# First FFN's convolution: gate kept with tokens on partitions, shifted by DMAs, only the product transposed

## The chip, the core and the metric

One core of a Trainium2 chip runs the whole program in one launch. The metric is the device time of one execution in microseconds; the figure before is the median of three.

## What is computed

A transformer block and a second layer of another kind run over 256 tokens of width 2048, in float32. Of the first block only its feed-forward network (FFN, hidden width 5632) matters here:

```python
def causal_dwconv(a, w, b):
    """a: (B,S,F); w: (CONV_WIDTH,F); y[t] = sum_j w[j] a[t-(CONV_WIDTH-1)+j] + b."""
    ...
h = modulate(rms_norm(x, g_ffn[l]), sh2, sc2)
a = causal_dwconv(h @ w_gate[l], conv_w[l], conv_b[l])
y = (jax.nn.silu(a) * (h @ w_up[l])) @ w_down[l]
```

`CONV_WIDTH` is 3: each hidden feature of token t takes the gate of tokens t, t-1 and t-2, with a weight for each and a bias. The second layer's FFN is the same without the convolution.

## The kernel before

Every product of the program is made the same way. A weight slab of 4x128 rows by 512 columns (1 MB) comes by DMA into one of four `raw` slots. Each half of it is split in two float32r parts: ScalarE (ACT) rounds it into `whi` (L955), VectorE (DVE) subtracts and writes `wlo` (L1489). TensorE (PE) then runs 12 matmuls of 512 columns for the half (L444 to L446): two feature tiles, two blocks of 128 tokens, three terms each. There are four places for halves (`RING = 4`), so ACT may split half idx once PE has used half idx - 4, and SyncE (SP) reloads a slot once DVE has split both of its halves (`slab`, L259). Each engine walks the halves in one fixed order; whatever else it does is hooked behind the split of some half: `body` runs `split(idx)`, then the hooks of idx (L958, L1508). A step that waits on an engine therefore holds up all later splits of that engine.

An FFN works in 11 blocks j of 512 hidden features: 8 halves of gate, 8 of up, 8 of down. The phases are a prologue (F1p: gate and up of block 0, 16 halves), a loop of 9 passes (F1: gate of block it+1, down of block it, up of block it+1, 24 halves) and an end (F1e: gate and up of block 10, 16 halves, and the last down products, 16 halves). The names of the second FFN begin with F2.

The gate and up products leave PE with tokens on partitions (`lin`, PSUM); ACT drains the rows of tokens 0 to 127 (hook 11 for gate), DVE those of 128 to 255, into `gbuf` and `ubuf`. Down needs features on partitions. In the first FFN the convolution also works there:

- PE transposes `gbuf` after half 9 of a phase: `turn_gate` (L744), 8 transposes (L751); ACT copies them into `gpad` (L1245, hook 13).
- DVE convolves along the free dimension with weights as per-partition columns: `conv` (L1918), 4 `tensor_scalar` (L1925) and 8 `scalar_tensor_tensor` (L1930) of 128x256, at hooks 18 and 20 of a loop pass, 14 and 16 of F1p and F1e.
- ACT takes the sigmoid (L1251), DVE multiplies (`activate`, L1937): `cacc` is silu(a).
- PE transposes `ubuf` (`turn_up`, L731, 8 transposes, L740), at half 1 of the next pass; at half 17 for the last block. DVE multiplies with `cacc` into `hidf` (L1906), ACT rounds that into `hid_hi` (L1235), DVE makes `hid_lo` (L1910).

The second FFN has no convolution. There the product is made ahead of the transpose: GpSimd (POOL) multiplies the first 128 tokens of `ubuf` by `cacc` (L2308) and DVE the others on the way out of PSUM (L1945), and one `turn_up` a pass is all that PE transposes.

The 44 columns each of the three convolution weights and of the bias come in as rows at the start: four of the 14 small loads of `small_loads` (L279), which precede the modulation weights on SP's queue; the PE transposes them into columns (L504). `gfin` (1 MB, a row spread over all partitions) and `alr_raw` are loaded in the prologue (L390, L391).

## Time and profile before

| | us |
|---|---|
| median of 3 runs | 2743.21 (2741.9 to 2744.04) |
| the profiled execution, its own time | 2745.08 |
| its span, first to last instruction | 2743.3 |
| PE busy | 2656.0 (97%) |
| DVE / ACT / POOL busy | 1781.1 / 1291.8 / 228.0 |
| granted TensorE clock, mean | 0.994 |

The profiled execution lies 1.9 us over the median, and its span 1.8 us under its own time. An engine's busy share is an average over the program; which engine sets the time is read from the chain that ended last and from the waits in the stretch that is changed.

### The profile page before, as it was taken

What the parts mean: (1) busy time and instruction counts of PE and PEld (TensorE: products, weight loads), DVE (VectorE), ACT (ScalarE), POOL (GpSimd) and SP (SyncE); (2) the same over time, 40 slices, a digit from 0 to 9 for tenths busy, and PEclk for the clock granted to TensorE, in tenths of its full rate; (3) what the DMA queues carried; (4) which work ended last, traced back from release to release, by engine and by line L of the source; (5) the groups of instructions that cost most, each with busy time, mean ns of one, the idle gap of its engine ahead of it and who ended that gap; (6) DMA issues with size and microseconds to landing.
All of it is one profiled execution on the core that took longest, in us unless ns stands there. A gap on an engine that the chain in (4) does not pass through costs nothing.

```text
span 2743.3 us, 33296 instructions
## 1 busy us (share of the span) xinstructions
PE 2656.0 (97%) x12195; PEld 2185.9 (80%) x12195; DVE 1781.1 (65%) x1988; ACT 1291.8 (47%) x1546; POOL 228.0 (8%) x162
## 2 busy tenths in 40 slices
PE   1999999999998999999999999999999999999999
PEld 0787888788886888888888887887888888888887
DVE  6967776778776666666666854666655555555554
ACT  1435554445435444444444464556454444444443
POOL 0000000000010000000000210031001111111110
PEclk9999999999999999999999999999999999999999
DMA  9978776667866666666665455544555555555553
GB/s 373 380 250 287 273 254 216 237 229 253 312 227 213 216 203 208 207 207 208 204 207 186 170 168 190 183 133 138 169 184 192 191 188 194 183 193 190 189 194 138
DMA packets 273312, 585.46 MB, mean 213 GB/s; under 512 B 14577, under 2 KB 17037, under 8 KB 272325
## 3 DMA queue, kind: packets, MB, share of 16 engines
q1 hardware_dynamic: 273220, 584.23, 62.3%
q8 instruction: 59, 0.97, 0.1%
q14 instruction: 33, 0.26, 0.0%
HBM read 582.01 MB, written 2.11 MB: 213 GB/s over the span
## 4 chain that ended last, share of the span: by engine, by line
PE 89%; DMA 5%; DVE 4%; issue 1%; ACT 1%; SPq 1%; DVEq 0%; ACTq 0%
PE lin L444 28%; PE lin L446 27%; PE lin L445 27%; DMA sb_raw<-in_w_in_dram 2%; DMA sb_ada<-in_w_ada_dram 2%; DVE sb_wlo L1489 1%; DVE sb_acc L1608 1%; PE aux L740 1%; PE aux L474 1%; ACT sb_whi L955 1%; PE aux L904 1%; DMA sb_raw<-in_w_gate_dram 1%; DVE sb_ada_first L1506 0%; PE aux L751 0%; PE aux L489 0%
## 5 line engine op out<-in xcount | busy, mean ns | idle before, releaser
L1489 DVE TENSOR_TENSOR sb_wlo<-sb_raw,sb_whi 128x1024 fp32r<-128x1024 f32 x896 | 1102.5, 1235 | 840.1 <-ACT sb_whi L955 837.5
L955 ACT ACTIVATE sb_whi<-sb_raw 128x1024 fp32r<-128x1024 f32 x896 | 946.1, 1059 | 1278.3 <-PE lin L446 1158.2
L444 PE MATMUL lin<-sb_whi,sb_act_hi 128*128 128x512 f32 x2720 | 1080.8, 397 | 7.1 <-DVE sb_wlo L1489 4.5
L446 PE MATMUL lin<-sb_whi,sb_act_lo 128*128 128x512 f32 x2720 | 1061.9, 390 | 0.0
L445 PE MATMUL lin<-sb_wlo,sb_act_hi 128*128 128x512 f32 x2720 | 1060.5, 390 | 0.0
L444 PEld LDWEIGHTS lin<-sb_whi,sb_act_hi 128*128 128x128 f32 x2720 | 511.8, 188 | 118.9 <-issue 12.1
L446 PEld LDWEIGHTS lin<-sb_whi,sb_act_lo 128*128 128x128 f32 x2720 | 511.5, 188 | 109.0
L445 PEld LDWEIGHTS lin<-sb_wlo,sb_act_hi 128*128 128x128 f32 x2720 | 512.3, 188 | 104.1 <-issue 2.2
L444 PE MATMUL lin<-sb_whi,sb_hid_hi 128*128 128x512 f32 x704 | 275.2, 391 | 0.0
L446 PE MATMUL lin<-sb_whi,sb_hid_lo 128*128 128x512 f32 x704 | 274.1, 389 | 0.0
L445 PE MATMUL lin<-sb_wlo,sb_hid_hi 128*128 128x512 f32 x704 | 273.9, 389 | 0.0
L446 PEld LDWEIGHTS lin<-sb_whi,sb_hid_lo 128*128 128x128 f32 x704 | 132.1, 188 | 27.5
L445 PEld LDWEIGHTS lin<-sb_wlo,sb_hid_hi 128*128 128x128 f32 x704 | 132.2, 188 | 27.0
L444 PEld LDWEIGHTS lin<-sb_whi,sb_hid_hi 128*128 128x128 f32 x704 | 132.2, 188 | 27.0
L1506 DVE SCALAR_TENSOR_TENSOR sb_ada_acc<-sb_ada_in,sb_small,sb_ada_acc 128x1024 f32<-128x1024 f32 x90 | 116.0, 1289 | 0.7 <-DVE sb_u_lo L1559 0.6
L2302 POOL TENSOR_TENSOR sb_yacc<-sb_yacc,sb_dstage 128x512 f32<-128x512 f32 x36 | 55.7, 1548 | 587.2 <-ACT sb_dstage L969 587.2
L2302 POOL TENSOR_TENSOR sb_x<-sb_x,sb_dstage 128x512 f32<-128x512 f32 x36 | 63.6, 1768 | 336.2 <-ACT sb_dstage L969 336.2
L2281 POOL TENSOR_TENSOR sb_y<-sb_y,sb_gt_row 128x512 f32<-128x512 f32 x4 | 6.3, 1574 | 818.1 <-DVE sb_gt_row L1865 764.9
L1608 DVE SCALAR_TENSOR_TENSOR sb_acc<-sb_ada,sb_small,sb_acc 128x3072 f32<-128x3072 f32 x14 | 47.8, 3417 | 10.3 <-DMA sb_ada<-in_w_ada_dram 9.8
L1930 DVE SCALAR_TENSOR_TENSOR sb_cacc<-sb_gpad,sb_par,sb_cacc 128x256 f32<-128x256 f32 x88 | 48.1, 588 | 5.7 <-DVE sb_cacc L1930 1.4
L2308 POOL TENSOR_TENSOR sb_ubuf<-sb_ubuf,sb_cacc 128x512 f32<-128x512 f32 x11 | 18.1, 1646 | 401.1 <-ACT sb_ubuf L969 401.1
L444 PE MATMUL lin<-sb_whi,sb_u_hi 128*128 128x512 f32 x128 | 50.4, 394 | 0.0
(334 smaller groups left out, 1684.2 us busy)
## 6 DMA issues: line engine op xcount, KB each, us to landing
sb_raw<-in_w_in_dram SPq DMA_DIRECT2D x88, 1024.0 KB, 7.5
sb_raw<-in_ffn_w_gu_dram SPq DMA_DIRECT2D x88, 1024.0 KB, 5.0
sb_ada_in<-in_w_ada_dram SPq DMA_DIRECT2D x128, 512.0 KB, 4.0
sb_raw<-in_gla_w_in_dram SPq DMA_DIRECT2D x48, 1024.0 KB, 5.1
sb_raw<-in_w_gate_dram SPq DMA_DIRECT2D x44, 1024.0 KB, 5.2
sb_raw<-in_w_up_dram SPq DMA_DIRECT2D x44, 1024.0 KB, 5.2
sb_raw<-in_w_down_dram SPq DMA_DIRECT2D x44, 1024.0 KB, 5.5
sb_raw<-in_ffn_w_down_dram SPq DMA_DIRECT2D x44, 1024.0 KB, 5.0
```

The source lines that it names most:

```text
L444: pe.matmul(o, h, whi[:, w], start=first and q == 0, stop=False)
L445: pe.matmul(o, h, wlo[:, w], start=False, stop=False)
L446: m = pe.matmul(o, l, whi[:, w], start=False, stop=last and q == 1)
L474: m = pe.transpose(aux[n % 4][:, q * S + tb * P:q * S + (tb + 1) * P], src[:, tb, (2 * g + q) * P:(2 * g + q + 1) * P], ident)
L740: m = pe.transpose(aux[f // 2][:, f % 2 * S + tb * P:f % 2 * S + (tb + 1) * P], src[:, tb, f * P:(f + 1) * P], ident)
L904: m = pe.matmul(bank[:, tb * GC:(tb + 1) * GC], keys[:, c], queries, start=e == 0, stop=e == 1)
L955: act.activation(whi[:, idx % RING * HALF:(idx % RING + 1) * HALF], raw[:, idx // 2 % RING, idx % 2 * HALF:(idx % 2 + 1) * HALF], ACT.Copy ...
L1489: dve.tensor_tensor(wlo[:, c], raw[:, idx // 2 % RING, idx % 2 * HALF:(idx % 2 + 1) * HALF], whi[:, c].bitcast(fp32), ALU.subtract).then_i ...
L1506: dve.scalar_tensor_tensor(acc[:, c], ada_in[:, half, :], cact[:, ds(kt, 1)], acc[:, c], ALU.mult, ALU.add).then_inc(sem("ada_sum"), 1)
L1608: m = dve.scalar_tensor_tensor(acc, new, cact[:, kt:kt + 1], acc, ALU.mult, ALU.add)
L1930: m = dve.scalar_tensor_tensor(cacc[:, f, :], gpad[:, f, 2 - k:2 - k + S], col(w, f), cacc[:, f, :], ALU.mult, ALU.add)
L2302: pool.tensor_tensor(y[:, 0, s], y[:, 0, s], dstage[:, c % 2, :], ALU.add).then_inc(sem("dstage_free"), 1)
```

## The change

The gate stays with tokens on partitions. Two more tiles, `gprev[0]` and `gprev[1]`, hold it one and two tokens late: after the gate's drains, ACT issues four DMAs from `gbuf` (hook 12): for d of 1 and 2, one of 128-d partitions with 4 KB each and one of d partitions with 2 KB each (the tokens that cross from the first block of 128 to the second). The weights and the bias of a block are rows of 512, spread over all partitions by four DMAs of SP (`conv_rows`, 256 KB each) into `crow`, where `gfin` was; `gfin` is loaded later, behind the fourth slab of the last down products. DVE's convolution is 6 `tensor_tensor` of 128x1024 in three parts, at hooks 16, 18 and 20 of a loop pass and 14, 15 and 16 of F1p and F1e; part 0 waits for `crow` alone, part 1 for all four shifting DMAs. `turn_gate`, `gate_pad`, `hidf` and four of the small loads at the start go. From there on the block follows the second FFN: POOL and DVE multiply `ubuf` by `cacc`, PE transposes the product, ACT rounds it out of PSUM and DVE subtracts. The sigmoid and the activation of F1p and F1e move from hook 18 to 17.

```diff
-    gpad = at("gpad", [P, 4, S + 2], ARENA + 32 * KB)
+    gprev = [at(f"gprev{n}", [P, TB, NB], ARENA + (32, 45)[n] * KB) for n in range(2)]
+    crow = at("crow", [P, 4, NB], CONST + 10 * KB + 512)
     cacc = at("cacc", [P, 4, S], ARENA + 37 * KB)
     csig = at("csig", [P, 4, S], ARENA + 41 * KB)
-    hidf = at("hidf", [P, 4, S], ARENA + 45 * KB)
...
-            (1, 0, rows(A["b_ada"][0, 3 * D:5 * D])), (1, 32, rows(A["conv_b"][0])), (1, 76, rows(A["conv_w"][0, 0])),
-            (2, 0, rows(A["conv_w"][0, 1])), (2, 44, rows(A["conv_w"][0, 2])), (2, 88, rows(A["gla_b_a_2"][0])),
-            (2, 96, rows(A["g_final"])), (2, 112, rows(A["gla_g_norm_2"][0])),
+            (1, 0, rows(A["b_ada"][0, 3 * D:5 * D])),
+            (2, 0, rows(A["gla_b_a_2"][0])), (2, 8, rows(A["g_final"])), (2, 24, rows(A["gla_g_norm_2"][0])),
...
+            def conv_rows(j):
+
+                if not (isinstance(j, int) and j == 0):
+                    sp.wait_ge(sem("conv_made"), 6 * j)
+                for k in range(4):
+                    src = A["conv_w"][0, k:k + 1, :] if k < 3 else A["conv_b"][0:1, :]
+                    sp.dma_start(crow[:, k, :], src[:, ds(j * NB, NB)].to_broadcast([P, NB])).then_inc(sem("crow_in"), 16)
+
...
-                sp.dma_start(gfin[:], A["g_final"].rearrange("(a n) -> a n", a=1).to_broadcast([P, D])).then_inc(sem("late_in"), 16)
+                conv_rows(0)
...
                 gate_up(it, name, 24, 0, it + 1, w_g, g0)
                 if n == 0:
+                    conv_rows(it + 1)
                     for half in range(2):
                         ada_chunk(110 + 2 * it + half, 7 + it, half)
...
             gate_up(0, name + "e", 32, 0, FB - 1, w_g, g0)
+            if n == 0:
+                conv_rows(FB - 1)
             gate_up(0, name + "e", 32, 4, FB - 1, w_u, u0)
             for s, (c, b) in enumerate(TAIL):
                 j = FB - 2 + b
                 slab(0, name + "e", 32, 8 + s, w_d[:, 4 * j:4 * j + 4, c * NB:(c + 1) * NB])
+                if n == 0 and s == 3:
+                    sp.wait_ge(sem("conv_made"), 6 * FB)
+                    sp.dma_start(gfin[:], A["g_final"].rearrange("(a n) -> a n", a=1).to_broadcast([P, D])).then_inc(sem("late_in"), 16)
...
-                pe.wait_ge(free0 if n == 0 else sem("up_mul"), g if n == 0 else j + 1)
+                pe.wait_ge(sem("up_mul"), base + j + 1)
...
-            def turn_gate(j):
-                g = G0[name + "p"] + (3 if isinstance(j, int) and j == 0 else 6 * j - 1)
-                pe.wait_ge(free0, g)
-                pe.wait_ge(free1, g)
-                pe.wait_ge(sem("gpad_made"), j)
-                for f in range(4):
-                    for tb in range(TB):
-                        m = pe.transpose(aux[2 + f // 2][:, f % 2 * S + tb * P:f % 2 * S + (tb + 1) * P],
-                                         gbuf[:, tb, f * P:(f + 1) * P], ident)
-                m.then_inc(sem("gate_T"), 1)
...
                 if idx == 5 and n == 0:
-                    pe.wait_ge(sem("gpad_made"), FB - 1)
                     pe.wait_ge(sem("hid_made"), FB - 1)
                     ada_rows(3)
-                if idx == 9 and n == 0:
-                    pe.wait_ge(sem("gt_made"), 2)
-                    turn_gate(FB - 1)
                 if idx == 17:
+                    if n == 0:
+                        pe.wait_ge(sem("gt_made"), 2)
                     turn_up(FB - 1)
                 if idx == 24 and n == 0:
-                    pe.wait_ge(sem("gpad_made"), FB)
+                    pe.wait_ge(sem("hid_made"), FB)
...
             def hid_high(j, to=hid_hi):
 
-                if n == 0:
-                    act.wait_ge(sem("hidf_made"), j + 1)
-                    act.activation(to[:], hidf[:], ACT.Copy).then_inc(sem("hid_h"), 1)
-                else:
-                    act.wait_ge(sem("up_T"), base + j + 1)
-                    for e in range(2):
-                        act.activation(to[:, 2 * e:2 * e + 2, :].rearrange("p k t -> p (k t)"), aux[e][:], ACT.Copy).then_inc(sem("hid_h"), 1)
-
-            def gate_pad(j):
-
-                act.wait_ge(sem("gate_T"), j + 1)
+                act.wait_ge(sem("up_T"), base + j + 1)
                 for e in range(2):
-                    m = act.activation(gpad[:, 2 * e:2 * e + 2, 2:], aux[2 + e][:].rearrange("p (k t) -> p k t", k=2), ACT.Copy)
-                m.then_inc(sem("gpad_made"), 1)
+                    act.activation(to[:, 2 * e:2 * e + 2, :].rearrange("p k t -> p (k t)"), aux[e][:], ACT.Copy).then_inc(sem("hid_h"), 1)
+
+            def shift_gate(j):
+
+                act.wait_ge(free1, G0[name + "p"] + (3 if isinstance(j, int) and j == 0 else 6 * j - 1))
+                act.wait_ge(free0, G0[name + "p"] + (3 if isinstance(j, int) and j == 0 else 6 * j - 1))
+                if isinstance(j, int) and j == 0:
+                    act.wait_ge(sem("zeros_made"), 1)
+                for d in (1, 2):
+                    act.dma_start(gprev[d - 1][d:P, :, :], gbuf[0:P - d, :, :]).then_inc(sem("shift_in"), 16)
+                    act.dma_start(gprev[d - 1][0:d, 1, :], gbuf[P - d:P, 0, :]).then_inc(sem("shift_in"), 16)
+
+            def gate_drain(it, phase, gper, j, **token):
+                if n == 0 and not (isinstance(j, int) and j == 0):
+                    act.wait_ge(sem("conv_made"), 6 * j)
+                drain(it, phase, gper, 0, 8, gbuf[:, 0, :], **token)
 
             def sigmoid(j):
                 if n == 0:
                         add(7 + q, lambda q=q: scaled_pair(6 + q, g_n1, hi=hi2))
                     add(9, lambda: chunk_squares(3))
                     add(11, last_root)
-                add(11, lambda: drain(it, phase, gper, 0, 8, gbuf[:, 0, :], **token))
+                add(11, lambda: gate_drain(it, phase, gper, j, **token))
                 if n == 0:
-                    add(13, lambda: gate_pad(j))
-                add(12 if n else 22 if phase == name else 18, lambda: sigmoid(j))
+                    add(12, lambda: shift_gate(j))
+                add(12 if n else 22 if phase == name else 17, lambda: sigmoid(j))
...
             def hidden(j, x_hi=hid_hi, x_lo=hid_lo):
 
                 dve.wait_ge(sem("up_T"), base + j + 1)
-                if n == 0:
-                    dve.wait_ge(sem("act_made"), j + 1)
-                    for e in range(2):
-                        m = dve.tensor_tensor(hidf[:, 2 * e:2 * e + 2, :].rearrange("p k t -> p (k t)"), aux[e][:],
-                                              cacc[:, 2 * e:2 * e + 2, :].rearrange("p k t -> p (k t)"), ALU.mult)
-                    m.then_inc(sem("hidf_made"), 1)
-                    dve.wait_ge(sem("hid_h"), j + 1)
-                    dve.tensor_tensor(x_lo[:], hidf[:], x_hi[:].bitcast(fp32), ALU.subtract).then_inc(sem("hid_made"), 1)
-                else:
-                    dve.wait_ge(sem("hid_h"), FB + 2 * j + 2)
-                    for e in range(2):
-                        m = dve.tensor_tensor(x_lo[:, 2 * e:2 * e + 2, :].rearrange("p k t -> p (k t)"), aux[e][:],
-                                              x_hi[:, 2 * e:2 * e + 2, :].rearrange("p k t -> p (k t)").bitcast(fp32), ALU.subtract)
-                    m.then_inc(sem("hid_made"), 1)
-
-            def conv(j, e):
-
-                if e == 0:
-                    dve.wait_ge(sem("gpad_made"), j + 1)
-                fs = (2 * e, 2 * e + 1)
-                col = lambda w, f: w[:, ds(4 * j + f, 1)]
-                for f in fs:
-                    m = dve.tensor_scalar(cacc[:, f, :], gpad[:, f, 2:], col(conv_w2, f), col(conv_b, f), ALU.mult, ALU.add)
-                m.then_inc(sem("conv_made"), 1)
-                for k, w in ((1, conv_w1), (2, conv_w0)):
-                    dve.wait_ge(sem("conv_made"), 6 * j + 3 * e + k)
-                    for f in fs:
-                        m = dve.scalar_tensor_tensor(cacc[:, f, :], gpad[:, f, 2 - k:2 - k + S], col(w, f), cacc[:, f, :], ALU.mult, ALU.add)
-                    m.then_inc(sem("conv_made"), 1)
+                dve.wait_ge(sem("hid_h"), 2 * (base + j) + 2)
+                for e in range(2):
+                    m = dve.tensor_tensor(x_lo[:, 2 * e:2 * e + 2, :].rearrange("p k t -> p (k t)"), aux[e][:],
+                                          x_hi[:, 2 * e:2 * e + 2, :].rearrange("p k t -> p (k t)").bitcast(fp32), ALU.subtract)
+                m.then_inc(sem("hid_made"), 1)
+
+            taps = lambda k: crow[:, k:k + 1, :].to_broadcast([P, TB, NB])
+            conv_t, conv_u = (t[:].rearrange("p (b k) t -> p b (k t)", b=TB) for t in (cacc, csig))
+
+            def conv(j, part):
+
+                done = lambda k: dve.wait_ge(sem("conv_made"), 6 * j + k)
+                if part == 0:
+                    dve.wait_ge(sem("crow_in"), 64 * j + 64)
+                    dve.wait_ge(free0, G0[name + "p"] + (3 if isinstance(j, int) and j == 0 else 6 * j - 1))
+                    dve.wait_ge(free1, G0[name + "p"] + (3 if isinstance(j, int) and j == 0 else 6 * j - 1))
+                    dve.tensor_tensor(conv_t, gbuf[:], taps(2), ALU.mult).then_inc(sem("conv_made"), 1)
+                    done(1)
+                    dve.tensor_tensor(conv_t, conv_t, taps(3), ALU.add).then_inc(sem("conv_made"), 1)
+                    return
+                if part == 1:
+                    dve.wait_ge(sem("shift_in"), 64 * j + 64)
+                dve.tensor_tensor(conv_u, gprev[part - 1][:], taps(2 - part), ALU.mult).then_inc(sem("conv_made"), 1)
+                done(2 * part + 1)
+                dve.tensor_tensor(conv_t, conv_t, conv_u, ALU.add).then_inc(sem("conv_made"), 1)
+                done(2 * part + 2)
 
...
             def up(it, phase, gi, upto, j):
+                drained(it, phase, upto)
+                dve.wait_ge(sem("act_made"), base + j + 1)
                 if n == 0:
-                    drain(it, phase, gi, upto, ubuf[:, 1, :])
+                    dve.tensor_tensor(ubuf[:, 1, :], lin[gi % 2][1][:], flat(cacc)[:, NB:2 * NB], ALU.mult).then_inc(free1, 1)
                 else:
-                    drained(it, phase, upto)
...
-                    add(9, lambda: (dve.wait_ge(sem("tt_T"), 3 * KT // 2), link(dve.memset(gpad[:, :, 0:2], 0.0)),
+                    add(9, lambda: (dve.wait_ge(sem("tt_T"), 3 * KT // 2), dve.memset(gprev[0][0:2, 0, :], 0.0),
+                                    link(dve.memset(gprev[1][0:2, 0, :], 0.0)), dve.nop().then_inc(sem("zeros_made"), 1),
                                     link(dve.memset(yacc[:, 1, :], 0.0))))
                 if n == 0:
-                    add(18 if phase == name else 14, lambda: conv(j, 0))
-                    add(20 if phase == name else 16, lambda: conv(j, 1))
-                add(16 if n else 22 if phase == name else 18, lambda: activate(j))
+                    for part in range(3):
+                        add((16 + 2 * part) if phase == name else 14 + part, lambda part=part: conv(j, part))
+                add(16 if n else 22 if phase == name else 17, lambda: activate(j))
...
             def up(g, j):
-                if n == 1:
-                    pool.wait_ge(free0, g)
-                    pool.wait_ge(sem("act_made"), base + j + 1)
-                    pool.tensor_tensor(ubuf[:, 0, :], ubuf[:, 0, :], cacc[:].rearrange("p a t -> p (a t)")[:, 0:NB], ALU.mult).then_inc(sem("up_mul"), 1)
+                pool.wait_ge(free0, g)
+                pool.wait_ge(sem("act_made"), base + j + 1)
+                pool.tensor_tensor(ubuf[:, 0, :], ubuf[:, 0, :], cacc[:].rearrange("p a t -> p (a t)")[:, 0:NB], ALU.mult).then_inc(sem("up_mul"), 1)
...
-            else:
-                up(2 + G0[name + "e"] + 2, FB - 1)
+            up(2 + G0[name + "e"] + 2, FB - 1)
```

## Rows read from the trace of the kernel before

**Rows 1.** The page, parts 1, 4 and 5: engines, the chain that ended last, one group.

```profile
PE 2656.0 (97%) x12195; PEld 2185.9 (80%) x12195; DVE 1781.1 (65%) x1988; ACT 1291.8 (47%) x1546; POOL 228.0 (8%) x162
...
PE 89%; DMA 5%; DVE 4%; issue 1%; ACT 1%; SPq 1%; DVEq 0%; ACTq 0%
...
L2308 POOL TENSOR_TENSOR sb_ubuf<-sb_ubuf,sb_cacc 128x512 f32<-128x512 f32 x11 | 18.1, 1646 | 401.1 <-ACT sb_ubuf L969 401.1
```

**Rows 2.** The chain in order of time (start us, us, what): PE transposes of both FFNs.

```profile
1187.76 0.87 PE aux L751 x8
...
1456.16 0.87 PE aux L751 x8
...
2125.83 0.88 PE aux L740 x8
2192.01 0.87 PE aux L740 x8
```

**Rows 3.** Window of one pass (us; PE, PEld, DVE, ACT, POOL busy; PEclk, DMA share, GB/s).

```profile
1029.70:1096.80 67.10, 67.10 (x306) 55.71 (x305) 44.27 (x49) 31.24 (x34) 6.19 (x4) 1.00 0.61 204
```

**Rows 4.** DVE groups by form in the first FFN.

```profile
L1489 DVE TENSOR_TENSOR sb_wlo<-sb_raw,sb_whi 128x1024 fp32r<-128x1024 f32 x261 | 321.3, 1236 | 214.7 <-ACT sb_whi L955 214.4
L1930 DVE SCALAR_TENSOR_TENSOR sb_cacc<-sb_gpad,sb_par,sb_cacc 128x256 f32<-128x256 f32 x88 | 48.1, 588 | 5.7 <-DVE sb_cacc L1930 1.4 <-DVE sb_cacc L1925 1.4
L1925 DVE TENSOR_SCALAR sb_cacc<-sb_gpad,sb_par,sb_par 128x256 f32<-128x256 f32 x44 | 16.0, 404 | 0.0
```

**Rows 5.** Timeline of the start, SP: small loads, then the first modulation piece.

```profile
4.45 0.42 SPq L288 DMA_DIRECT2D sb_parr<-in_conv_b_dram  x1
4.92 1.08 SPq L288 DMA_DIRECT2D sb_parr<-in_conv_w_dram  x3
...
7.10 2.06 SPq L295 DMA_DIRECT2D sb_ada<-in_w_ada_dram  x4
```

**Rows 6.** Window at the start, DMA engines at their fullest (columns as rows 3).

```profile
10.00:14.00 4.00, 0.00 (x0) 0.00 (x0) 0.81 (x3) 0.05 (x1) 0.00 (x0) 1.00 1.01 406
```

**Rows 7.** The DMA view of 3.5 to 8 us: packets.

```profile
DMA packets 582, 0.35 MB, mean 78 GB/s; under 512 B 200, under 2 KB 548, under 8 KB 582
```

**Rows 8.** DMA issues of the whole span: KB each, median us to landing.

```profile
out_dram<-sb_x SPq DMA_DIRECT2D x4, 512.0 KB, 2.7
...
sb_k_ixT<-sb_k_ixT SPq DMA_DIRECT2D x1, 64.0 KB, 5.1
```

**Rows 9.** Timeline of one pass: ACT, DVE and SP.

```profile
1117.97 1.06 ACT L955 ACTIVATE sb_whi<-sb_raw 128x1024 fp32r<-128x1024 f32 x1 [1.18 <-PE lin L446]
...
1136.28 1.23 DVE L1489 TENSOR_TENSOR sb_wlo<-sb_raw,sb_whi 128x1024 fp32r<-128x1024 f32 x1 [0.90 <-ACT sb_whi L955]
...
1112.16 17.59 SPq L263 DMA_DIRECT2D sb_raw<-in_w_up_dram  x4
1134.97 16.95 SPq L263 DMA_DIRECT2D sb_raw<-in_w_gate_dram  x4
```

**Rows 10.** Timeline of PE after an idle stretch, and the window there.

```profile
837.82 3.53 PE L474 MATMUL aux<-sb_con,sb_xs 128*128 128x128 f32 x16 [9.85 <-issue]
...
838.00:841.00 3.00, 3.00 (x15) 3.00 (x15) 0.86 (x2) 1.93 (x4) 0.00 (x0) 0.50 0.14 57
```

**Rows 11.** Timeline of the first FFN prologue: ACT, SP, DVE, PE.

```profile
868.32 1.06 ACT L955 ACTIVATE sb_whi<-sb_raw 128x1024 fp32r<-128x1024 f32 x1 [1.18 <-PE lin L446]
...
870.56 0.43 SPq L389 DMA_DIRECT2D sb_gt_bias<-in_b_ada_dram  x1
...
888.69 0.73 DVE L1925 TENSOR_SCALAR sb_cacc<-sb_gpad,sb_par,sb_par 128x256 f32<-128x256 f32 x2
...
896.50 1.06 PE L740 MATMUL aux<-sb_con,sb_ubuf 128*128 128x128 f32 x8 [1.03 <-issue]
```

**Rows 12.** Timeline of the first FFN's end: ACT, DVE, PE.

```profile
1524.08 1.06 ACT L955 ACTIVATE sb_whi<-sb_raw 128x1024 fp32r<-128x1024 f32 x1 [1.17 <-PE lin L446]
...
1538.34 2.36 DVE L1489 TENSOR_TENSOR sb_wlo<-sb_raw,sb_whi 128x1024 fp32r<-128x1024 f32 x2
...
1549.20 1.04 PE L740 MATMUL aux<-sb_con,sb_ubuf 128*128 128x128 f32 x8
```

More of the change, by code:

```diff
@@ L222, in build_program @@
     c_col, g_mix, g_ffn, g_n0, g_n1, b_sh1, b_sc1 = (par1[:, n * KT:(n + 1) * KT] for n in range(7))
-    b_sh2, b_sc2, conv_b, conv_w0 = par2[:, 0:16], par2[:, 16:32], par2[:, 32:76], par2[:, 76:120]
-    conv_w1, conv_w2, gla_b, g_fin, g_gla = par3[:, 0:44], par3[:, 44:88], par3[:, 88:96], par3[:, 96:112], par3[:, 112:116]
+    b_sh2, b_sc2 = par2[:, 0:16], par2[:, 16:32]
+    gla_b, g_fin, g_gla = par3[:, 0:8], par3[:, 8:24], par3[:, 24:28]
     sq_x, sq_g = small[:, 164:172], small[:, 172:180]
@@ L499, in _ @@
         none = lambda idx: None
-        pe.wait_ge(sem("par_in"), 15 * 16)
-        for n, rws in enumerate((112, 120, 116)):
+        pe.wait_ge(sem("par_in"), 11 * 16)
+        for n, rws in enumerate((112, 32, 28)):
             m = pe.transpose(aux[n][:, 0:rws], parr[0:rws, n, :], ident[0:rws, 0:rws])
@@ L742, in turn_up, with hooks @@
                 m.then_inc(sem("up_T"), 1)
-            def turn_gate(j):
-                g = G0[name + "p"] + (3 if isinstance(j, int) and j == 0 else 6 * j - 1)
-                pe.wait_ge(free0, g)
-                pe.wait_ge(free1, g)
-                pe.wait_ge(sem("gpad_made"), j)
-                for f in range(4):
-                    for tb in range(TB):
-                        m = pe.transpose(aux[2 + f // 2][:, f % 2 * S + tb * P:f % 2 * S + (tb + 1) * P],
-                                         gbuf[:, tb, f * P:(f + 1) * P], ident)
-                m.then_inc(sem("gate_T"), 1)
-            def hooks(j, at_gate, at_up):
+            def hooks(j, at_up):
                 def run(idx):
@@ L758, in run @@
                         turn_up(j - 1)
-                    if idx == at_gate and n == 0:
-                        turn_gate(j)
                 return run
@@ L766, in down @@
                     group(it, phase, per, gper, idx0 + 2 * c, gi + c, 2, run, 0, hid_hi, hid_lo)
-            run = hooks(0, 9, -1)
+            run = hooks(0, -1)
             x_hi, x_lo = (hi2, lo2) if n else (hi, lo)
@@ L781, in ffn @@
             with pe.Fori(0, FB - 2) as it:
-                run = hooks(it + 1, 9, 1)
+                run = hooks(it + 1, 1)
                 group(it, name, 24, 6, 0, 0, 8, run, x_hi=x_hi, x_lo=x_lo)
@@ L1587, in _ @@
         dve.wait_ge(sem("par_T"), 1)
-        dve.tensor_copy(par2[:], aux[1][:, 0:120])
-        dve.tensor_copy(par3[:], aux[2][:, 0:116])
+        dve.tensor_copy(par2[:, 0:32], aux[1][:, 0:32])
+        dve.tensor_copy(par3[:, 0:28], aux[2][:, 0:28])
         dve.tensor_copy(par1[:], aux[0][:, 0:112]).then_inc(sem("par_cols"), 1)
@@ L1939, in up @@
             def up(it, phase, gi, upto, j):
+                drained(it, phase, upto)
+                dve.wait_ge(sem("act_made"), base + j + 1)
                 if n == 0:
-                    drain(it, phase, gi, upto, ubuf[:, 1, :])
+                    dve.tensor_tensor(ubuf[:, 1, :], lin[gi % 2][1][:], flat(cacc)[:, NB:2 * NB], ALU.mult).then_inc(free1, 1)
                 else:
-                    drained(it, phase, upto)
-                    dve.wait_ge(sem("act_made"), base + j + 1)
                     dve.scalar_tensor_tensor(ubuf[:, 1, :], lin[gi % 2][1][:], rstd[:, 1:2], flat(cacc)[:, NB:2 * NB], ALU.mult, ALU.mult).then_inc(free1, 1)
```

## The prediction

> **What bounds the kernel now.** I read the engines' busy shares first: PE is busy for 97% of the span, and the chain that ended last is PE for 89% of it [rows 1]. So in the first FFN the question is what PE no longer has to do, and whether anything makes it wait. The chain in order of time gives the pass: from one group of the gate's transposes to the one four passes later it is 268.40 us, 67.10 a pass; in the second FFN, which has one group of 8 transposes a pass and not two, a pass takes 66.18 [rows 2]. A group listed at 0.87 us thus costs PE 0.9. One half of a pass is (67.10 - 1.8) / 24 = 2.72 us. The window of a pass shows no idle PE, DVE busy for 44.27 of 67.10 us and the DMA engines for 0.61 [rows 3]. DVE and the DMAs have room on average; but DVE serves everything in one order, and PE has at most four halves of weights ahead of it. What counts is the longest time for which DVE can stand still.
>
> **Start.** Four small loads go. SP needs 0.47 us for the first and 1.12 for the other three, ahead of the first modulation piece at 7.10 [rows 5]. From 10 us on the DMA engines are full [rows 6], so what starts earlier ends earlier: -1.6 us (bounds -1.6 and 0).
>
> **Transposes of the gate.** 11 groups go, 9 in the loop: -0.9 us each where nothing else waits. The dependent copies on ACT go with them.
>
> **DVE.** The convolution was 8 x 588 + 4 x 404 ns = 6.3 us a block [rows 4]. The new one is six operations of 128x1024 with two inputs; the nearest row is the split, 1.24 us [rows 4], so 7.4 us, 2.45 a part. The multiplication into `hidf` becomes one on the way out of PSUM, and one subtraction from PSUM stays. DVE's sum hardly moves. POOL's multiplication, 1.65 us [rows 1], runs as in the second FFN, whose passes show no wait: nothing in the loop, while ubuf's drain keeps its place. ACT's four DMA issues at hook 12, some 0.4 us each as SP's are [rows 5], fill 1.7 us ahead of its split of half 13; the gap that it has between splits is 1.2 us [rows 9] or more, and four halves of lead cover the rest. The 1 MB of `crow` a pass adds 2.6 us of DMA in 67, and its wait for the block before is long over when SP gets there: hidden in the loop.
>
> **The shifting DMAs.** This is the step that decides. The first moves 127 rows of 4 KB. How are rows dealt to the 16 DMA engines? In 3.5 to 8 us the trace counts 582 packets: 200 under 512 B, and 348 of 512 B, which are the 348 rows of the 14 small loads [rows 7]. The tiny ones are one report of each engine that took part. With 16 engines in each of the 15 loads (the constants' reports fall in here too) there would be 240. If each load uses the largest number up to 16 that divides its rows, there are 16 for the constants, 8 x 16 for the loads of 16 and 32 rows, 4 x 11 for those of 44, 8 for 8 rows and 4 for 4: 200, exactly. 127 is a prime number, so 127 rows go to one engine; 126 rows go to 14, nine on each. The Trainium skill (DMA: Bandwidth & Descriptors, Why a DMA increments its semaphore by 16 and not by 1) states this rule for DMAs issued by SP and ACT and gives 127 partitions as a case of one engine; by it the time is the one forecast here, by an even deal it would be the 2737.6 of the first rival. As far as [rows 7] reach, the trace agrees.
>
> One engine moves 406 / 16 = 25.4 GB/s when full [rows 6]. 127 x 4096 B take 20.5 us on it, the nine rows of the second transfer behind them 1.5: 22.0 us. The fixed part of a DMA I take from the output's: 2.7 us to landing for 512 KB that need 1.3, so 1.4 [rows 8]. No row shows one engine alone, nor SBUF to SBUF in this size; the nearest of its kind, 64 KB, landed after 5.1 us [rows 8], mostly fixed cost. Bounds for the rate: 27 GB/s, and 204 / 16 / 0.61 = 21 GB/s, what a busy engine moves in a pass [rows 3]: 20 to 27 us.
>
> **A pass.** ACT splits half 12 at 1117.97 [rows 9], as half 8 ends, and issues from 1119.0; the data moves from 1120.4. The same engine also carries its sixteenth of each slab, 65.5 KB or 2.6 us. SP issues four slabs from 1112.16 on, one in 5.8 us, and the next at 1134.97 [rows 9]: some 1 us is left of one, and three more come, 8.8 us. All of this work is done at 1120.4 + 22.0 + 8.8 = 1151.2, in whatever order the engine takes it. DVE gets to part 1 of the convolution behind the split of half 18, at 1137.5 [rows 9], 0.9 earlier without the transposes, and stands still there for 14.6 us. Behind it wait the splits of half 19 and later, and for these PE, SP's reloads and ACT's sigmoid. Part 1 ends at 1153.7, the split of half 19 at 1154.9. PE wants that half ten halves after the end of half 8: 1145.2. So PE waits 9.7 us. After an idle stretch of 9.85 us PE ran its next 3 us at a granted clock of 0.50 [rows 10], 1.2 GHz in place of 2.4: 1.6 us more. A pass: +9.7 + 1.6 - 0.9 = +10.4, nine passes **+94**.
>
> **Prologue.** ACT's split of half 12 is at 868.32 [rows 11], so the shift's data starts at about 871. There SP's queue is full: the rest of a slab, half a MB of modulation weights, gt_bias [rows 11], `crow` in place of gfin, alr_raw and four slabs, some 20 us for each engine. If that engine takes turns, both ends are near 871 + 20 + 22 = 913; I take 911 for the shift. From the start of part 1 to turn_up there are part 1, a split, part 2 (6.1 us), and then, from the end of the old convolution, half of which starts at 888.69 and takes 2.5 us, to turn_up at 896.50 [rows 11], 5.3, plus 0.5 because POOL's 1.65 us now stand at its end. 911 + 11.9 = 922.9 against 896.5, and 1.6 for the clock: **+28** (bounds +12 if the shift went first, +30). SP's `conv_rows(1)` waits for part 2 at some 917, and the first down slab behind it; it lands by 930, and ACT wants it four halves after turn_up, near 934: hidden, by little.
>
> **End.** DVE has least room here. Even with the shift on time, part 1 comes where half of the old convolution was, splits 16 and 17 end 2.5 us later than before, PE waits about 1 us for half 17 and 1 us for the product, and the group of transposes that goes is used up: +1.1. Then the shift: issued from 1525.1, moving from 1526.5, with three slabs done at 1556.3; DVE is there at 1539.5, when split 15 of the pair from 1538.34 ends [rows 12]. That is 16.8 late, and turn_up, at 1549.20 before, moves by as much; with the clock **+19.5**. gfin, and the four last slabs behind it on SP, wait for that convolution too; ACT wants the first of them when half 20 ends, some 8 us after turn_up, and its landing takes about that: hidden.
>
> **Sum.** -1.6 + 94 + 28 + 19.5 = +140 us. The profiled execution took 2745.08 us, so 2885; the median was 1.9 lower: **2883 us**, 5% slower.
>
> **Rivals.** (1) The rows are dealt evenly, or on at least two engines. Then the shift must land by 1145.2 - 1.2 - 2.5 = 1141.5, 21 us after it starts; two engines take half of 22, so it is hidden in the loop. The loop gives 9 x -0.9 = -8.1, the start -1.6, the end +1.1. In the prologue 1 MB more shares the engines: `crow` lands 2.6 us later, near 883, where DVE holds three splits back for it, and turn_up moves from 896.5 to 899.5: +3. Sum -5.6: 2737.6, faster. For it: DMAs of this kernel with 128 rows do spread. Against it: the count of 200. This is also where the result turns: below about 21 us of landing the change gains, above it each microsecond costs one in every pass. (2) One engine, but slower, as rows go from SBUF to SBUF: at half the rate each block waits 22 us more, 11 blocks, 3120 us. Nothing in the rows speaks for it but that none shows such a transfer. (3) The engine serves the shift ahead of the slabs; then slabs land late, not the shift. A slab is asked for some 16 us before ACT wants it, and would come up to 22 us late: the wait moves to ACT's split, its length is much the same, since that engine's work is. It gives 2860 to 2900 and counts with the forecast. (4) The DMAs land late, but something hides most of it. DVE's splits can't be further ahead than PE's four places, so I see nothing that would.
>
> **How the numbers follow.** A change under 0.2%, 5.5 us, could hardly be told from none. Forecast with (3): 0.88. Its range comes from the rate (20 to 27 us of transfer: -2 to +5 us a block) and from the slabs that cross it (8.8 us of work counted, 2.6 for each more or less). Stalls of 4 us less to 5 more in each of 9 passes, and as much at both ends, give about 2835 to 2940; with some of the slabs' work out of the way, or a rate and a slab both worse, 2790 to 2985. Rival (1) 0.06, half of it over 0.2% faster, half within; rival (2) 0.04; rival (4), 2745 to 2780, 0.02. The range 2790 to 2985 leaves out some 0.18. Faster 0.04, same 0.03, slower 0.93.
>
> **What would show it.** Right: the waits give PE a wait of some 10 us in each pass for DVE's split (L1489), and DVE one of about 15 us ahead of part 1, ended by a DMA into gprev; that DMA lands some 30 us after its issue; the pass grows from 67.1 to about 77.5 us; the granted clock falls below 1 in these passes; the transposes of gbuf are gone. Wrong: a pass of 66.2 us and a landing under 15 us is rival (1); a landing over 45 us is rival (2); ACT waiting for raw is rival (3). The operations of the convolution away from 1.24 us, or SP's first modulation piece not at 5.5 us, would make those terms wrong alone.

## The result, and the profile after

The changed kernel takes **2874.51 us** (median of 4 runs, 2871.99 to 2875.4) against 2742.56 us for the kernel before beside it: ratio 1.0481, 95% interval 1.0469 to 1.0493. The profiled execution took 2874.49 us, with a span of 2872.5 us. The forecast was 2883 us.

The page first, parts 1 and 4, then one of PE's groups and the convolution's first operation on the shifted gate:

```profile
PE 2679.2 (93%) x12107; PEld 2199.0 (77%) x12107; DVE 1806.3 (63%) x1912; ACT 1278.4 (45%) x1535; POOL 246.9 (9%) x173
...
PE 83%; ACTq 5%; DVE 4%; DMA 4%; issue 2%; ACT 1%; SPq 0%; POOL 0%; DVEq 0%; POOLq 0%
...
L457 PE MATMUL lin<-sb_whi,sb_hid_hi 128*128 128x512 f32 x704 | 285.1, 405 | 86.4 <-DVE sb_yacc L1950 76.2
...
L1927 DVE TENSOR_TENSOR sb_csig<-sb_gprev,sb_crow 128x1024 f32<-128x1024 f32 x22 | 27.8, 1265 | 45.2 <-DMA sb_gprev<-sb_gbuf 45.2
```

PE's share has fallen from 97% to 93%, and on the chain that ended last from 89% to 83% [rows 1]. What is new there is ACTq with 5%: not ScalarE's work, but ScalarE's sequencer issuing DMAs. The waits name who stood for whom (us in total, times, longest):

```profile
PE lin L457 <- DVE sb_yacc L1950: 76.2, 9, 8.8
PE lin L457 <- DVE sb_wlo L1491: 37.5, 7, 12.2
...
ACT sb_whi L953 <- issue: 143.8, 11, 19.5
...
DVE sb_csig L1927 <- DMA sb_gprev<-sb_gbuf: 45.2, 11, 11.7
```

PE waits nine times, once a pass, 8.5 us on average, for VectorE's addition of the down product (L1950). That isn't the wait that was forecast (the split of half 19, L1491); none of the 37.5 us for that line falls between the transposes of block 1 and those of block 9. ACT stood 143.8 us in 11 blocks in which it waited for nothing but its own issuing, 13.1 us a block. The timeline of one pass gives the order:

```profile
1088.00 0.63 ACTq L1242 DMA_DIRECT2D sb_gprev<-sb_gbuf  x1
1088.66 10.65 ACTq L1243 DMA_DIRECT2D sb_gprev<-sb_gbuf  x1
1099.34 0.84 ACTq L1242 DMA_DIRECT2D sb_gprev<-sb_gbuf  x1
1100.21 0.64 ACTq L1243 DMA_DIRECT2D sb_gprev<-sb_gbuf  x1
1100.97 1.06 ACT L953 ACTIVATE sb_whi<-sb_raw 128x1024 fp32r<-128x1024 f32 x1 [12.15 <-issue]
...
1102.06 1.23 DVE L1491 TENSOR_TENSOR sb_wlo<-sb_raw,sb_whi 128x1024 fp32r<-128x1024 f32 x1 [11.98 <-ACT sb_whi L953]
1103.20 0.68 DVE L1950 TENSOR_TENSOR sb_yacc<-sb_yacc,lin 128x512 f32<-128x512 f32 x1
...
1104.12 0.79 PE L457 MATMUL lin<-sb_whi,sb_hid_hi 128*128 128x512 f32 x1 [8.23 <-DVE sb_yacc L1950]
...
1121.07 1.23 DVE L1927 TENSOR_TENSOR sb_csig<-sb_gprev,sb_crow 128x1024 f32<-128x1024 f32 x1 [3.70 <-DMA sb_gprev<-sb_gbuf]
```

ACT issues the 127-row DMA in 0.63 us. The next issue, of **one row** of 2 KB (L1243), takes 10.65 us. In another pass the two look different, and the stall is as long:

```profile
1165.26 0.57 ACTq L1243 DMA_DIRECT2D sb_gprev<-sb_gbuf  x1
1165.86 10.65 ACTq L1242 DMA_DIRECT2D sb_gprev<-sb_gbuf  x1
```

Here the one-row DMA goes in 0.57 us and the 126-row one behind it (L1242) takes the 10.65. While ACT stands there, its split of half 13 is not made; VectorE waits 11.98 us for it, and with that split stands the addition L1950 that frees PE's accumulator. PE waits 8.23 us. VectorE gets to part 1 late because of this, so it waits only 3.70 us more for the landing; PE's four halves of lead cover that, as an experiment below shows.

The windows (columns as in rows 3) show a pass, the shift's data on its way alone, and PE after its gap; then comes the DMA view of the second of them.

```profile
1067.64:1144.21 76.57, 68.33 (x297) 55.83 (x296) 46.76 (x41) 29.96 (x33) 7.80 (x5) 0.96 0.61 203
1092.50:1099.00 6.50, 3.39 (x15) 2.46 (x14) 0.00 (x0) 0.00 (x0) 0.00 (x0) 1.00 0.06 26
1104.20:1106.00 1.80, 1.80 (x5) 1.42 (x6) 1.80 (x2) 0.69 (x2) 1.17 (x2) 0.50 0.83 188
1106.00:1108.00 2.00, 2.00 (x7) 1.62 (x6) 2.00 (x2) 0.00 (x0) 0.64 (x1) 0.65 0.97 358
```

```profile
DMA packets 41, 0.17 MB, mean 26 GB/s; under 512 B 0, under 2 KB 0, under 8 KB 41
```

The pass has 68.33 us of busy PE in 76.57 us, where before all 67.10 were busy [rows 3]. The shift's packets of 4096 B pass one by one: 41 in 6.5 us, 0.159 us each, 26 GB/s, 0.06 of the 16 engines' time, which is one of sixteen. After the gap PE works at a granted clock of 0.50, 1.2 GHz, for some 3 us.

The chain in order of time shows the two ends and the passes:

```profile
868.19 15.12 ACTq L1242
...
883.34 17.02 DMA sb_gprev<-sb_gbuf
...
913.77 1.06 PE aux L753 x8
...
990.62 0.88 PE aux L753 x8
...
1607.59 0.88 PE aux L753 x8
...
1632.84 10.55 ACTq L1243
...
1644.28 20.75 DMA sb_gprev<-sb_gbuf
...
1677.04 0.87 PE aux L753 x8
```

From the transposes of block 1 to those of block 9 it is 616.97 us, 77.12 a pass for the eight passes between. (All pass times below are taken between these two groups.) In the first block and the last both costs are on the chain, one behind the other: ACT's blocked issue, then 17.02 and 20.75 us of the DMA's landing. Against the profiled execution of before the 129.2 us of the span come in these places: 3.9 less by the start of the first FFN, 21.2 more from there to the first group (913.77 for 896.50 [rows 11]), 89.8 in the nine passes, 20.7 in the last block, and 1.5 behind it.

### The profile page after: what moved, and what is told of

Read it like the earlier page. It is cut to its first block, busy times and chain, and to the rows that moved or that the text cites. A ratio compares the mean times of both kernels' runs of the same rounds, so it can differ in the third digit from the quotient of the medians.

```text
span 2872.5 us, 33148 instructions
## 1 busy us (share of the span) xinstructions
PE 2679.2 (93%) x12107; PEld 2199.0 (77%) x12107; DVE 1806.3 (63%) x1912; ACT 1278.4 (45%) x1535; POOL 246.9 (9%) x173
## 4 chain that ended last, share of the span: by engine, by line
PE 83%; ACTq 5%; DVE 4%; DMA 4%; issue 2%; ACT 1%; SPq 0%; POOL 0%; DVEq 0%; POOLq 0%
PE lin L457 26%; PE lin L459 26%; PE lin L458 26%; ACTq L1243 3%; ACTq L1242 2%; DMA sb_ada<-in_w_ada_dram 2%; DMA sb_gprev<-sb_gbuf 1%; ACT sb_whi L953 1%; DVE sb_wlo L1491 1%; DMA sb_raw<-in_w_in_dram 1%; DVE sb_acc L1610 1%; PE aux L753 1%; PE aux L487 1%; PE aux L902 1%; PE aux L502 0%
## 5 line engine op out<-in xcount | busy, mean ns | idle before, releaser
L1491 DVE TENSOR_TENSOR sb_wlo<-sb_raw,sb_whi 128x1024 fp32r<-128x1024 f32 x896 | 1124.7, 1261 | 916.1 <-ACT sb_whi L953 910.8
L457 PE MATMUL lin<-sb_whi,sb_hid_hi 128*128 128x512 f32 x704 | 285.1, 405 | 86.4 <-DVE sb_yacc L1950 76.2
L458 PE MATMUL lin<-sb_wlo,sb_hid_hi 128*128 128x512 f32 x704 | 282.2, 401 | 0.0
L459 PE MATMUL lin<-sb_whi,sb_hid_lo 128*128 128x512 f32 x704 | 281.7, 400 | 0.0
L2307 POOL TENSOR_TENSOR sb_ubuf<-sb_ubuf,sb_cacc 128x512 f32<-128x512 f32 x22 | 38.4, 1747 | 703.6 <-ACT sb_ubuf L967 703.6
L1927 DVE TENSOR_TENSOR sb_csig<-sb_gprev,sb_crow 128x1024 f32<-128x1024 f32 x22 | 27.8, 1265 | 45.2 <-DMA sb_gprev<-sb_gbuf 45.2
```

Of the source, the lines that this page charges most:

```text
L457: pe.matmul(o, h, whi[:, w], start=first and q == 0, stop=False)
L458: pe.matmul(o, h, wlo[:, w], start=False, stop=False)
L459: m = pe.matmul(o, l, whi[:, w], start=False, stop=last and q == 1)
L1491: dve.tensor_tensor(wlo[:, c], raw[:, idx // 2 % RING, idx % 2 * HALF:(idx % 2 + 1) * HALF], whi[:, c].bitcast(fp32), ALU.subtract).then_i ...
L2307: pool.tensor_tensor(ubuf[:, 0, :], ubuf[:, 0, :], cacc[:].rearrange("p a t -> p (a t)")[:, 0:NB], ALU.mult).then_inc(sem("up_mul"), 1)
```

## The experiments

**One engine or fourteen.** The first experiment splits the 127-row transfer so that no part has a prime count above 16.

```
-                    act.dma_start(gprev[d - 1][d:P, :, :], gbuf[0:P - d, :, :])...
+                    for a, b in ((0, 126), (126, P - d)) if d == 1 else ((0, P - d),):
+                        act.dma_start(gprev[d - 1][a + d:b + d, :, :], gbuf[a:b, :, :])...
-                    dve.wait_ge(sem("shift_in"), 64 * j + 64)
+                    dve.wait_ge(sem("shift_in"), 80 * j + 80)
```

> The shift by one row is issued as 126 rows and one more row, instead of 127 rows. Theory (the 127 packets of 4,096 bytes that one DMA engine takes one after the other are the cause): 126 rows go to 14 engines, the fifth issue of ScalarE costs 0.6 to 0.9 us, its 10.6 us in the issue behind the 127-row DMA are gone, no wait of TensorE is left in the passes, and the time is 2736 to 2742 us, ratio to the kernel before 0.998 to 1.000. Rival (copies between SBUF tiles are slow as such, or ScalarE's issues block whatever the count of engines): a stall of 5 us or more stays in each pass and the time is above 2790 us.

Measured: 2742.61 us, 0.6 above the expected range, ratio 0.9997 (0.9989 to 1.0006): 132 us are back with one more DMA a block. Timeline of ACT's sequencer in a pass, then two groups of the chain:

```profile
1052.17 1.44 ACTq L1243 DMA_DIRECT2D sb_gprev<-sb_gbuf  x2
1053.64 0.74 ACTq L1244 DMA_DIRECT2D sb_gprev<-sb_gbuf  x1
1054.41 1.36 ACTq L1243 DMA_DIRECT2D sb_gprev<-sb_gbuf  x1
1055.80 0.67 ACTq L1244 DMA_DIRECT2D sb_gprev<-sb_gbuf  x1
```

```profile
965.74 0.88 PE aux L753 x8
...
1496.32 0.87 PE aux L753 x8
```

Five issues take 4.3 us, none is blocked, PE waits 0.4 us in eight passes together, and a pass takes 66.32 us. The theory holds: the one-engine DMA is the loss.

**Everything but the shift by one.** The loop over d becomes `for d in (2,)`, VectorE waits for `32 * j + 32`, and both parts read `gprev[1]`.

> The two DMAs of the shift by one row are left out, and part 1 reads the tile that is shifted by two rows (so that tap reads the wrong row); everything else of the change is there. Theory (the one-engine DMA is the whole loss): no wait of TensorE in the passes, time 2735 to 2741 us, that is 5 to 1 us below the kernel before from the start and the gate transposes. Rival (the broadcast rows, the 1.24 us operations or the new places of the convolution cost as well): 2745 us or more.

Measured: 2738.94 us, ratio 0.9986 (0.9977 to 0.9995), a pass of 66.22 us. The rows as broadcasts, the 1.2 us operations and their new places cost nothing in the loop; the transposes give back 67.10 - 66.22 = 0.88 us a pass.

**Which of the two waits costs?** ScalarE's blocked issue and the late landing come from the same DMA. Two kernels take one away each, a third takes both. In the first of them ACT's order is changed:

```
-                for d in (1, 2):
-                    act.dma_start(gprev[d - 1][d:P, :, :], ...)
+                for d in (2, 1):
                     act.dma_start(gprev[d - 1][0:d, 1, :], ...)
+                for d in (2, 1):
+                    act.dma_start(gprev[d - 1][d:P, :, :], ...)
```

> The same four DMAs, in the order: two rows, one row, 126 rows, 127 rows. Nothing is issued behind the 127-row DMA in the block any more. Theory (two costs lie one over the other: ScalarE's blocked issue, and the landing 33 us after the issue, and either alone would hold TensorE up): ScalarE is free after 3 us, VectorE then stands at part 1 for the DMA, TensorE waits for the split after it, the pass stays 75 to 78 us and the time 2855 to 2875 us. Rival (only the blocked issue costs): pass 67 to 69 us, time 2750 to 2775 us.

Measured: 2918.25 us, ratio 1.0645 (1.063 to 1.066), above both expectations. Timeline of a pass:

```profile
1099.62 1.23 ACTq L1242 DMA_DIRECT2D sb_gprev<-sb_gbuf  x2
1100.88 1.50 ACTq L1244 DMA_DIRECT2D sb_gprev<-sb_gbuf  x2
...
1135.51 1.23 DVE L1928 TENSOR_TENSOR sb_csig<-sb_gprev,sb_crow 128x1024 f32<-128x1024 f32 x1 [16.56 <-DMA sb_gprev<-sb_gbuf]
...
1139.40 0.80 PE L457 MATMUL lin<-sb_whi,sb_act_hi 128*128 128x512 f32 x1 [12.83 <-DVE sb_wlo L1492]
```

Here is the picture that was forecast: ACT is free after 2.8 us, VectorE stands at part 1 for 16.56 us until the data is there, 35.9 us after the first issue, and PE waits 12.83 us for the split behind it. A pass takes 81.75 us, for the 75 to 78 expected. So removing ScalarE's stall makes the kernel slower. With the stall VectorE comes to part 1 late, and most of the DMA's time has passed by then; without it VectorE is there early and waits for all of the rest, with the splits of the next halves behind it.

The second keeps the blocked issue and takes away the landing. In the nine passes:

```
-                dve.tensor_tensor(conv_u, gprev[part - 1][:], taps(2 - part), ALU.mult)...
+                dve.tensor_tensor(conv_u, (gprev[part - 1] if isinstance(j, int) else gbuf)[:], taps(2 - part), ALU.mult)...
```

with the wait for `shift_in` only where j is a number, and a wait for `64 * j` ahead of both gate drains.

> In the nine passes VectorE reads the gate in place of the shifted tiles and does not wait for them (so the convolution takes three times the same row there); the shifts are issued as before and awaited a block later, when they landed long ago. Theory (ScalarE's blocked issue is enough by itself): pass 77 us as in the changed kernel, time 2870 to 2876 us. Rival (the prediction's own: VectorE's wait for the landing is what costs): pass 67 to 68 us, time 2780 to 2790 us.

Measured: 2874.4 us, ratio 1.0483 (1.0467 to 1.0498), the changed kernel's time; a pass takes 76.96 us, and the waits have the same row:

```profile
PE lin L457 <- DVE sb_yacc L1952: 77.0, 9, 8.9
```

So in the changed kernel's passes the landing costs nothing, and the blocked issue is the whole of it. The prediction's own account of the passes is the one that falls here. (This kernel leaves the shift out of the convolution in the nine passes; it serves to time them only.)

The third has both edits:

> Both at once: the one-engine DMA issued last, so that nothing is issued behind it, and in the nine passes VectorE reads the gate in place of the shifted tiles and does not wait for them (the convolution takes the same row three times there). The 127 packets still go through one engine, beside the slabs. Theory (blocked issue and landing are the only two costs in the loop): pass 66 to 67 us; the first block and the last, where VectorE still waits, keep 30 to 45 us, 2770 to 2790 us. Rival (the weight slabs' last share, 8 to 9 us late behind these packets, holds TensorE up as well): pass over 68 us, 2800 us or more.

Measured: 2785.37 us, ratio 1.0156 (1.014 to 1.0171), a pass of 66.80 us. The theory holds. The one engine is as loaded as ever, and slabs do land late (ACT waits 95.6 us for gate slabs, in 19 places, 56.8 of it in the eight passes), but that costs 66.80 - 66.32 = 0.5 us a pass. What remains against the kernel with 14 engines is the first block and the last, where VectorE still waits: 17 and 19 us.

**When does the issue block?** Two doses put 61 and 97 rows, both prime, on the one engine: `((0, 66), (66, 127))` and `((0, 30), (30, 127))` in place of `((0, 126), (126, P - d))`.

> The shift by one row as 66 rows (11 engines) and then 61 rows (a prime, so one engine); the DMA of one row follows as before. Theory (ScalarE's next issue stands until the engine's queue has shrunk to what was left of it in the changed kernel: 10.6 us after the issue, some 44 of the 127 packets of 0.155 us were through, so some 83 were left): with 61 nothing blocks, every issue of ScalarE takes under 1.3 us, TensorE does not wait in the passes, 2739 to 2746 us. Rival (the issuing itself costs by the row, 10.65 us for 127, 84 ns each): the issue behind the 61 rows takes 5 us, the pass 68 to 70 us, 2755 to 2785 us.

> The shift by one row as 30 rows (15 engines) and then 97 rows (a prime, one engine). Theory (83 packets may be left): 14 packets fewer than 127 - 83 = 44 have to pass, that is 14 in place of 44, 4.6 us less: the issue behind takes 5.5 to 6.5 us, TensorE waits some 3.5 us a pass, pass 69.5 to 71.5 us, time 2775 to 2795 us. Rival (84 ns a row): the issue behind takes 8.1 us, TensorE waits 6 us, pass 73 us, time 2805 to 2820 us.

Measured: 2762.82 us, ratio 1.0079 (1.0064 to 1.0095), and 2822.53 us, ratio 1.0296 (1.028 to 1.0311). ScalarE's sequencer with 61 rows, then with 97:

```profile
1059.39 1.53 ACTq L1243 DMA_DIRECT2D sb_gprev<-sb_gbuf  x2
1060.95 0.86 ACTq L1244 DMA_DIRECT2D sb_gprev<-sb_gbuf  x1
```

```profile
999.49 1.59 ACTq L1243 DMA_DIRECT2D sb_gprev<-sb_gbuf  x2
1001.11 4.85 ACTq L1244 DMA_DIRECT2D sb_gprev<-sb_gbuf  x1
```

The issue behind takes 0.86 us with 61 rows, 4.85 with 97 (5.5 to 6.5 expected) and 10.65 with 127. A price of 84 ns a row would make it 5 and 8 us: that rival falls. How many packets had passed when the blocked issue went through? ACT's queue is q10 in the DMA view; 1087.00 to 1099.31 us with 127 rows, then 999.00 to 1005.96 with 97:

```profile
q10 hardware_dynamic: 44, 0.18, 3.6%
```

```profile
q10 hardware_dynamic: 58, 0.18, 6.9%
```

With 127 rows all 44 are theirs, and 83 are left. With 97, 30 of the 58 are the other 30 rows and 15 the reports of their 15 engines, so 13 have passed and 84 are left. So the issue behind waits until some 83 packets are left, as if the engine's queue had room for that many. From 97 to 127 rows it is 5.8 us for 30 packets, a little more than 30 x 0.159 = 4.8. All the doses have packets of 4096 B, so whether packets are counted, or their 340 KB, isn't shown. The passes behave as the theory has them: 66.70 us with 61, where VectorE waits 3.9 us a pass for the landing and PE only 2.1 in eight passes together; 72.22 with 97 (69.5 to 71.5 expected). The totals don't (2739 to 2746 and 2775 to 2795 expected), since I had counted the loop alone. In the first block and the last the landing still counts; the chain of the 61-row kernel near its end:

```profile
1533.45 18.93 DMA sb_gprev<-sb_gbuf
```

A 61-row DMA is long enough there to be waited for. Against the kernel with 14 engines the first group of transposes comes 5.9 us later (905.15 for 899.30) and the last block takes 8.5 us more; with 97 rows it is 6.7 and 15.2, and 9 x 5.9 = 53 in the passes, 75 in all, as the spans have it (2817.6 for 2742.0).

**Another queue for the same DMAs.** ACT's `shift_gate` is moved to GpSimd, at the head of its pass, shapes unchanged.

```
             with pool.Fori(0, FB - 2) as it:
+                if n == 0:
+                    shift_gate(it + 1)
...
+                    pool.dma_start(gprev[d - 1][d:P, :, :], gbuf[0:P - d, :, :])...
+                    pool.dma_start(gprev[d - 1][0:d, 1, :], gbuf[P - d:P, 0, :])...
```

> The four shifting DMAs unchanged in shape (127 rows and the rest), but issued by GpSimd, at the head of its pass. Theory (the count of engines belongs to the queue's way of dealing; on GpSimd's the 127 rows are spread, so nothing blocks and the landing is early): ScalarE loses its four issues, TensorE does not wait in the passes, pass 66 to 67 us, 2736 to 2745 us. Rival (127 rows go to one engine from any queue): ScalarE is free but the landing is 30 us and more after the issue, as with the one-engine DMA last: pass near 82 us, 2900 to 2925 us.

Measured: 2748.92 us, ratio 1.0022 (1.0013 to 1.0032). Timeline of GpSimd in a pass, then the DMA view of 20 us around it (KB, us to landing):

```profile
1055.57 0.60 POOL L2305 DMA_DIRECT2D sb_gprev<-sb_gbuf  x1 [22.76 <-DVE sb_gbuf L1515]
1056.17 0.51 POOL L2306 DMA_DIRECT2D sb_gprev<-sb_gbuf  x1
```

```profile
sb_gprev<-sb_gbuf POOLq DMA_DIRECT2D x1, 508.0 KB, 6.1
sb_gprev<-sb_gbuf POOLq DMA_DIRECT2D x1, 504.0 KB, 7.0
```

The same 127 rows (508 KB) land after 6.1 us and block nothing. 508 KB in 6.1 us are 85 GB/s at the least, so on this queue they are spread over several engines. The Trainium skill (DMA: Bandwidth & Descriptors, Why a DMA increments its semaphore by 16 and not by 1) says that GpSimd's queue gives some direct copies all 16 engines, with 127 partitions among its examples; the landing agrees. A pass takes 66.24 us, as expected. The total is 4 us above the range, and its trace puts that at the first block (group of transposes at 902.05, for 899.30 with 14 engines: 2.8 us later) and the last (4.1 us longer); how much of it is GpSimd's order was not separated.

**A cheaper start.** The next two start from the 126 + 1 rows. The first has `conv_rows(0)` ahead of the load of `gt_bias`:

> The split of the first experiment (126 rows and one row), and SP issues the convolution's four broadcast rows of block 0 ahead of the modulation's bias row instead of behind it. Theory (the 7.1 us that VectorE stood for the last of these rows at part 0 of block 0 made half of the 5.5 us gap of TensorE there): VectorE's wait falls to 5 us or less and TensorE's gap to 3 us or less, 2738 to 2741 us, ratio to the kernel before 0.9985 to 0.9995. Rival (the gap comes from the gate's slab on which ScalarE stood 13.3 us until 887.0): no change, 2742 to 2744 us.

Measured: 2742.86 us, ratio 1.0004 (0.9995 to 1.0013). VectorE's wait for `crow` fell to 4.0 us and PE's gap there to 2.8, as the theory had it, and then PE waits 2.9 us at 885.8, for VectorE behind ScalarE. The time is the rival's: ScalarE's wait for the gate's slab, behind the loads that share the DMA engines, was the next thing late. So the second also moves the two loads that crowd them, `gt_bias` behind the last gate slabs and `alr_raw` behind the fourth slab of the last down products.

> The version before (126 rows and one row, the convolution's rows first), and besides the modulation's bias row and the narrow GLA slice are loaded in the last stage instead of ahead of the first pass. Theory (what is left of TensorE's gaps near 881 and 887 us, 2.8 and 2.9 us, comes from ScalarE's 13 us of waiting for the gate's slab behind these loads, while the DMA engines are at 0.97 to 1.04 of their time): the two gaps fall below 1 us each, 2735 to 2740 us, ratio to the kernel before 0.9975 to 0.999. Rival (the last stage pays for the moved loads, or the gaps come from VectorE's and ScalarE's new work): 2741 to 2746 us.

Measured: 2740.31 us (11 runs, 2736.66 to 2743.78), ratio 0.9988 (0.9979 to 0.9997). That is 0.3 us above the expected range. PE's second gap has shrunk to 0.3 us, the first stays at 2.8 for the under 1 expected, and 1.7 are waited at the transposes for GpSimd's product. Of the versions that leave nothing out this is the fastest, 3 us below the kernel before and 134 below the change as it was made. 3 us, with an interval that ends at 0.9997, are at the edge of what can be told: it is no slower than before, and hardly faster.

## Why the prediction was right, and where it was not

The sign, the size and the source (127 rows on one engine) came out. The wait through which that source costs its time in the passes did not. That the time came within 9 us is in good part luck: two errors in the passes nearly cancel. Point by point:

- **Dealing of the rows: shown.** The count of 200 reports [rows 7] stood for one engine, and with the shift alone on its way 0.06 of the 16 engines' time is used, which is one. The change of 127 into 126 + 1 rows gives back 132 us, and the queue that deals otherwise lands the same rows in 6.1 us.
- **Rate of that engine: shown.** 25.4 GB/s worked out, 26 measured; 127 x 0.159 = 20.2 us for 20.5. From issue to the data in use in the pass shown it is 1121.07 - 1088.00 = 33.1 us, for a forecast of 32.2.
- **ACT's four issues: the step that failed.** "Some 0.4 us each ... fill 1.7 us" and covered by the lead. Unblocked they take mostly 0.6 to 0.9, at most 1.6, but the one behind the 127 rows takes 10.65 (or the next), ACT stands 13.1 us a block, and the kernel without any landing wait in its passes is exactly as slow.
- **The wait of a pass: right in size, wrong in place, and by two errors.** I put 14.6 us on VectorE at part 1 and 9.7 on PE for the split of half 19. In the changed kernel VectorE waits 3.70 there, at no cost, and PE waits 8.5 at the addition in front of it. Where the blocked issue is taken out, my mechanism shows, with 16.56 on VectorE and 12.83 on PE: I had sized it 3 us too low, with the data there 35.9 us after the first issue for 32.2. A pass is 77.12 us for a forecast of 77.5, nine passes +89.8 for +94, through a wait that I had not seen and a price that I had too small. By my mechanism alone the kernel would have taken some 2918 us.
- **Rivals (1) and (4).** Rival (4) said that something hides most of a late landing. For 127 rows nothing does once ScalarE isn't blocked: VectorE waits 16.56 us. Only ScalarE's stall hid it, at a price of its own. A 61-row DMA, some 9.7 us of transfer and so under the turning point of 21 us, costs 66.70 - 66.32 = 0.4 us a pass. That this is not the whole kernel was missed in my expectation: the first block and the last pay for it. Rival (1)'s sum, 2737.6, was a little low for 14 engines (2742.61): the loop gave -7.0 for -8.1, and the first block and the last lost more.
- **Rival (3), slabs late:** they are late, and it costs 0.5 us a pass. Counting it as another form of the same wait was wrong.
- **Start: -1.6.** SP's first modulation piece starts at 5.58, forecast 5.5, for 7.10 before [rows 5]:

```profile
5.58 2.07 SPq L294 DMA_DIRECT2D sb_ada<-in_w_ada_dram  x4
```

  By the first FFN the trace is 3.9 us ahead, not 1.6; with the same code there the experiments' traces stand 1.9 to 9.0 us ahead, so what is beyond the 1.5 of SP can't be told from scatter.
- **Prologue: +28 forecast, +21.2 measured.** The data was there at 900.4, not 911: the shift and the queued loads shared that engine for less long than the 20 + 22 us that I added up (883.34 + 17.02 in the chain).
- **End: +19.5 forecast, +20.7 measured,** but by 10.55 of blocked issue and 20.75 of landing in the chain, not by the landing alone. The 1.5 us behind it appear (1.5 to 1.8) in every version with the new convolution but the last two, which have 0.1 and 0.3; their cause was not looked for and is open.
- **Clock: 1.6 us a gap.** PE runs at 0.50 for some 3 us after the gap. Pass less gap is 77.12 - 8.5 = 68.6 for 66.2 without a wait, 2.4 us: somewhat more.
- **DVE's operations:** 1265 ns for the one that was watched, 1.24 forecast; **transposes** 0.88 for 0.9 a pass.

## What to carry to other kernels

Count the engines of a DMA before its bytes: 127 rows, a prime count, went out of ScalarE's queue on one engine, and 126 + 1 rows in place of 127 are worth 132 us here (GpSimd's queue for the same rows 126). An issue isn't free behind a long queue: here it cost a compute engine 4.85 us behind 97 packets of 4 KB on one engine and 10.65 behind 127, so put none behind more than some 80, and look for a share of "ACTq" on the chain. When two waits come from one source, removing one can cost more than leaving both (2918 for 2874 us): remove the source, and judge a loop and its first and last blocks apart.
